# A decoder block with two token mixers: branch A's products are dealt out up to slot 306 instead of 298, and the splits of the last weights follow them

## The edit

One constant: the end of the stretch over which branch A's products are dealt out.

```diff
-F_FIRST, F_END = 22, 300
+F_FIRST, F_END = 22, 308
```

## The program it belongs to

```python
h = rms_norm(x, norm_in)                       # x: (1, 2048, 1024)
u_a, v_a, z_a, q_b, k_b, v_b, z_b, gate_a, gate_b = split(h @ w_in)      # 9 x 1024 columns
y_a = gelu(u_a) * (tril(w_s) @ rms_norm(gelu(v_a)) + b_s) * silu(z_a)    # in chunks of 128 positions
# B: 8 heads of 128, strictly causal stick-breaking attention
#    A[t,s] = sigmoid(z_ts) * prod_{s<j<t} (1 - sigmoid(z_tj)),  z = q.k / sqrt(128)
y_b = (A @ v_b) * silu(z_b)
p_a, p_b = y_a @ w_o_gmlp, y_b @ w_o_sb
x = x + (sigmoid(gate_a) * p_a + sigmoid(gate_b) * p_b) @ w_out
return rms_norm(x, norm_final)
```

## The kernel as it stood

| what | value |
|---|---|
| median of 3 runs | 2497.97 us (2497.81 to 2502.23) |
| the profiled execution's own time | 2500.26 us |
| its span in the profile | 2498.4 us |
| TensorE (PE) busy | 2454.3 us, 98% |
| VectorE (DVE) busy | 1569.4 us, 63% |
| ScalarE (ACT) busy | 1285.4 us, 51% |
| GpSimd (POOL) busy | 1231.3 us, 49% |

### One profiled run, no edit

One profiled execution on the slowest core, in us unless ns is written; L12 is line 12 of the kernel. 1 busy time (PEld: TensorE's weight loads), 2 busy tenths in 40 slices (PEclk: granted clock), 3 DMA queues, 4 the chain that ended last, 5 costly groups with the idle time before them and its releaser, 6 DMA issues. The chain is left out here.

```text
span 2498.4 us, 34393 instructions
## 1 busy us (share of the span) xinstructions
PE 2454.3 (98%) x11669; PEld 2037.5 (82%) x11669; DVE 1569.4 (63%) x2046; ACT 1285.4 (51%) x2316; POOL 1231.3 (49%) x1095
## 2 busy tenths in 40 slices
PE   7999999999999999999999989999999999999998
PEld 5888888878887888888888868888888888788887
DVE  7554455564576544555555578888788888624676
ACT  6553334434355534244444477777777777511342
POOL 2672022243334400135555557778877777724554
PEclk9999999999999999999999999999999999999999
DMA  3465544433332344455666454344343344487642
GB/s 124 146 222 199 168 139 126 131 103 124 105 97 77 99 137 152 137 157 176 175 178 177 147 164 127 96 120 139 113 118 117 109 121 122 172 291 275 230 160 110
DMA packets 282109, 367.47 MB, mean 147 GB/s; under 512 B 15832, under 2 KB 164320, under 8 KB 281952
## 3 DMA queue, kind: packets, MB, share of 16 engines
q1 hardware_dynamic: 278352, 358.94, 45.6%
q10 hardware_dynamic: 3600, 6.56, 0.7%
HBM read 243.80 MB, written 121.63 MB: 146 GB/s over the span
## 5 line engine op out<-in xcount | busy, mean ns | idle before, releaser
L1351 PE MATMUL in_bank<-carried_hi,in_w_hi 128*128 128x512 f32 x1540 | 605.7, 393 | 9.3 <-DVE carried_last L1143 3.8
L1354 PE MATMUL in_bank<-carried_hi,in_w_lo 128*128 128x512 f32 x1540 | 600.2, 390 | 0.0
L1353 PE MATMUL in_bank<-carried_lo,in_w_hi 128*128 128x512 f32 x1540 | 600.1, 390 | 0.0
L573 POOL TENSOR_TENSOR in_sums<-carried_stage 128x512 f32<-128x512 f32 x55 | 75.5, 1373 | 597.4 <-DMA carried_stage<-in_w_in 355.9
L1351 PEld LDWEIGHTS in_bank<-carried_hi,in_w_hi 128*128 128x128 f32 x1540 | 289.6, 188 | 72.3 <-DVE carried_last L1143 5.5
L1978 DVE TENSOR_TENSOR_SCAN att_rest<-att_z_ps,att_rest 128x512 f32<-128x512 f32 (+3 forms) x288 | 317.1, 1102 | 37.6 <-ACT att_z_ps L1924 21.9
L1354 PEld LDWEIGHTS in_bank<-carried_hi,in_w_lo 128*128 128x128 f32 x1540 | 289.4, 188 | 60.9
L1353 PEld LDWEIGHTS in_bank<-carried_lo,in_w_hi 128*128 128x128 f32 x1540 | 289.7, 188 | 57.9
L732 ACT ACTIVATE in_w_hi<-in_sums 128x512 fp32r<-128x512 f32 x220 | 138.2, 630 | 345.9 <-PE in_bank L1354 226.4
L1008 DVE TENSOR_TENSOR in_w_lo<-in_sums,in_w_hi 128x512 fp32r<-128x512 f32 x220 | 216.8, 986 | 44.4 <-ACT in_w_hi L732 40.2
L1878 POOL TENSOR_TENSOR carried_lo<-carried_wide,carried_hi 128x512 fp32r<-128x512 f32 x152 | 197.0, 1298 | 0.0
(11 more groups left out here) (240 smaller groups left out, 5406.1 us busy)
## 6 DMA issues: line engine op xcount, KB each, us to landing
carried_stage<-in_w_in SPq DMA_DIRECT2D x112, 512.0 KB, 4.6
carried_wide<-ya_T SPq DMA_DIRECT2D x64, 256.0 KB, 3.4
uz_T<-in_o SPq DMA_DIRECT2D x32, 256.0 KB, 5.1
carried_wide<-in_w_in SPq DMA_DIRECT2D x8, 1024.0 KB, 9.3
v_sums<-carried_wide SPq DMA_DIRECT2D x8, 1024.0 KB, 8.7
in_sums<-v_sums SPq DMA_DIRECT2D x8, 1024.0 KB, 6.2
carried_stage<-v_sums SPq DMA_DIRECT2D x8, 1024.0 KB, 6.2
va<-carried_wide SPq DMA_DIRECT2D x8, 1024.0 KB, 8.5
```

The source lines that it names most:

```text
L1351: pe.matmul(bank[:, :], hi, a_hi[:, i, k], start=opens and k == 0, stop=False, skip_group_check=True)
L1353: pe.matmul(bank[:, :], hi, a_lo[:, i, k], start=False, stop=False, skip_group_check=True)
L1354: mm = pe.matmul(bank[:, :], lo, a_hi[:, i, k], start=False, stop=k == HALF_K - 1, skip_group_check=True)
```

## Expected

The prediction took TensorE to bound the attention stage. A load landing 6.8 us after the earlier read, less about half a microsecond, gave 2498.0 + 6.3 = 2504.3 us, range 2499.0 to 2508.5.

## Measured

Change in run time: +0.41%.

| | before | changed |
|---|---|---|
| median, 5 runs each | 2497.99 us | 2509.9 us (2507.35 to 2511.25) |
| ratio, 95% interval | | 1.0041 (1.0029 to 1.0052) |
| span of the profiled execution | 2498.4 us | 2508.0 us |
| stage three's first matmul, same execution | 2163.50 | 2173.13 |

The kernel became slower by 11.9 us at the medians; the ratio's interval is 7 to 13 us. The two spans differ by 9.6 us, and all of it is there when stage three begins: 2173.13 - 2163.50 = 9.63. From there to the end both take the same, 334.9 us (2508.0 - 2173.13 and 2498.4 - 2163.50).

A forecast was written before the change was run, and what follows sets the result against it.

The forecast's parts named there:

- the last weighting: GpSimd's last multiplication finishing a piece's weights, in the attention's tail: to end about where it did before, at 2156.2.
- The load's chain: Attention's tail: last split ends 2158.7, y_b's first load issued 2159.0, landed 2164.4, 6.8 us after the earlier read at 2157.56.
- The path to TensorE: Attention's end: ScalarE, working in order, cannot copy the last three transposes before y_b's first chunk has landed.
- About half a microsecond comes back: Behind the late read of y_b's first chunk: later transposes wait ready, returning about half a microsecond.
- should about cancel: Branch A's eight products leave full stretches for slots 299 to 306, where TensorE was nearly full too: about no net change.
- Stage three gives nothing back: Stage three starts behind a barrier and is full on TensorE, so none of the delay is recovered there.
- The strongest way to the other side: Products fill holes in slots 299 to 306, tail some 5 us earlier, time 2496; faster by over 0.2% given 0.05.

## Looking back

### Why the prediction was right in its cause and short in its size

The prediction was 2504.3 us (2499.0 to 2508.5), slower by 6.3; measured were 2509.9 us, against 2498.0 before. The direction and the cause (a load that comes too late) held. The size did not, and the time lies above the range: one link of the chain, the last weighting, came later than forecast, and a term that was to give half a microsecond back cost 1.2 us.

The main cause of the loss is the load of y_b's first chunk, held back by the last splits of `w_o_sb`. With the change ScalarE waited 6.45 us for that load (none before); VectorE, which takes the chunk's low half from ScalarE's split, waited behind it, and the gating of a finished block of y_b came behind that in VectorE's list; TensorE needed this gating before it could overwrite the block's PSUM tile, and stood for 7.23 us. With the changed kernel's load released from its last four splits alone, which never touch the load's buffer, the time fell from 2509.9 to 2502.25 us (2500.44 for the kernel before beside it), and 7.4 of the 9.5 us by which stage three had begun later came back. With only the last eight splits of `w_o_sb` moved late in the kernel before, the wait was 6.36 us and the time 2508.18 us. With only the load held until the last weighting in the kernel before, it was 2507.16 us. And releasing the load in the kernel before changed nothing (2499.77 us). So the wait is the cause, the splits' places make the wait, and the products' places don't.

The traces give the size of each term; stage three began 9.63 us later, and that is the difference of the two spans.

- *The load's chain.* The prediction let the last split end at 2158.7, the load go out at 2159.0 and land at 2164.4, 6.8 us after ScalarE's read before (2157.56). Measured: 2160.64, 2160.86 and a read at 2166.01, 8.45 us later. The term that was sized wrong here is the last weighting on GpSimd: it was to end "about where it did, at 2156.2", and ended at 2158.15. The two splits behind it cost what was said (2.53 us), and the load was 0.3 us quicker (5.1 against 5.4). Of the 2.0 us, 1.1 were there in VectorE's scan that the weighting reads (it ended at 2156.01, 2154.93 before), and 0.9 came on GpSimd, which had to work off splits first: it began the weighting 1.05 us after that scan, without a wait, where before it had waited for the scan 0.91 us and began 0.15 us after it.
- *The path to TensorE.* The prediction let the late load hold TensorE by the three copies behind it on ScalarE. The wait that ended last was VectorE's gating of the finished block, behind the chunk's low half; the copies were held too, but their products come later. On this path nothing comes back: from ScalarE's read to TensorE's restart it was 2.10 us (2166.01 to 2168.11), before 2.17 (2157.56 to 2159.73).
- *"About half a microsecond comes back" behind the read.* This term has the wrong sign. From the read to stage three the changed kernel took 7.12 us, the one before 5.94: 1.2 us more. The prediction counted on transposes that wait ready and left out that TensorE, idle for 7.23 us, comes back at a lower clock. Busy time by stretch, the 13 last matmuls of the attention, first of the kernel before, then of the changed one:

```profile
2159.70:2162.40 2.70, 2.47 (x13) 1.93 (x13) 2.68 (x6) 1.01 (x3) 0.00 (x0) 1.00 0.26 97
```

```profile
2168.10:2172.00 3.90, 3.89 (x13) 3.40 (x13) 2.84 (x6) 1.02 (x3) 0.00 (x0) 0.50 0.18 67
```

  The same 13 matmuls take 2.7 us at a granted clock of 1.00 (2.4 GHz) and 3.9 us at 0.50 (1.2 GHz). The Trainium skill says in "TensorE: Matmul & The Clock Gate", part 1 (The HAM clock gate), that TensorE runs at 1.2 GHz when it has been idle and at 2.4 GHz when it is kept busy; the two rows show these two levels, the lower one behind the hole.
- *The eight products that move from full stretches into slots 299 to 306 "should about cancel".* Nearly: with the load released, the changed kernel was still 1.8 us above the kernel before (ratio 1.0009, 1.0000 to 1.0018), and the copy of slot 322 came 1.7 us late counted from branch A's first product, as it did in the changed kernel. With only the last eight splits moved it wasn't late. So 1.7 of the 9.63 us come with the rest of the change: the products, or the other splits that follow them. TensorE was idle 1.3 us more in 1495 to 2100, that is long before the tail (2.54 us with the change, 1.26 before). Which of the many moved products and splits makes it was not tried, and stays open.
- *"Stage three gives nothing back"* held: 334.9 us from its first matmul to the end, before and after.

6.56 us more between the copy and the read, 1.2 us from the clock and 1.9 us from the copy's being late (1.7, and 0.15 by which the first product itself came later in that execution) are the 9.63 us; the 6.3 that were forecast are 6.8 less the half microsecond. What lies between 9.63 and the 11.9 us at the medians is the spread of the kernel before: its profiled execution took 2500.26 us, and its median was 2497.99 us in one set of executions and 2500.44 us in another.

The strongest way to the other side was that the products would fill TensorE's holes and the tail run some 5 us earlier. TensorE's idle time in 2120 to 2160 went from 4.1 us to 3.5 us, and the tail did not run earlier.

### What to carry to other kernels

Work that moves towards the end of a stage is priced by what waits for it to end, not by its own time: splits that ended at 2160.64 instead of 2148.16 us made a load late that had 3.8 us to spare, and the engines that read the load had other work listed behind it, among it a gating that TensorE waited for and that did not need the load. A wait on the count of all splits is wider than what the buffer needs: here the last four splits used the other half of the ring, and waiting for the rest gave back most of the loss with one number changed. And holes on TensorE like these, of 4.95 and 7.23 us, have to be priced with the matmuls that run at half the clock after them.

### What was not expected of the hardware

TensorE's clock after a hole returned at different points. After 7.23 us without work in the changed kernel the 13 matmuls before the barrier ran at a granted clock of 0.50, and stage three's first stretch (2173.1 to 2176.0) at 1.00. After 7.13 us in the kernel with only the splits late, and after 4.95 us in that with the load delayed, the clock was still 0.50 for stage three's first matmuls, at least until 2175.8 and 2171.8. Those two took 336.8 us (2508.7 - 2171.86) and 336.3 us from stage three's first matmul to the end, the changed kernel 334.9. So nearly the same hole, 7.23 and 7.13 us, cost 1.2 us behind it in one execution and about 3 us in the other (1.2 before stage three and 1.9 in it); what decides it these runs don't show.
